# Joining two products over the parts of x in two of four feed forwards, with the norm at the output

## What was changed

The two parts of x, and of the hidden activations, become halves of one tensor. In feed forwards 1 and 3 (`PAIRED`) one product of 512 columns multiplies the rounded weights with both parts, into both halves of a PSUM bank; the rest of the weights still meets the rounded x in 256 columns, in the first half. VectorE adds the halves with `tensor_reduce`. Gate is then multiplied with the inverse norm as before, up isn't: the output of the feed forward is multiplied with it in `add_h`. The last pair of row blocks of the output (`k` 6 and 7) is not joined.

```diff
-        xh = sb("xh", [P, KC, T], F32R)
-        xl = sb("xl", [P, KC, T], F32R)
-        ah = sb("ah", [P, FC, T], F32R)
-        al = sb("al", [P, FC, T], F32R)
+        xx = sb("xx", [P, 2, KC, T], F32R)
+        aa = sb("aa", [P, 2, FC, T], F32R)
+        xh, xl, ah, al = xx[:, 0], xx[:, 1], aa[:, 0], aa[:, 1]
...
-                    e.matmul(ps[:, 0:n1 - n0], hi[:, k, :], x.hi[:, k0 + j, n0:n1], start=first and j == 0, stop=False)
-                    e.matmul(ps[:, 0:n1 - n0], hi[:, k, :], x.lo[:, k0 + j, n0:n1], start=False, stop=False)
+                    if pair:
+                        e.matmul(ps.rearrange("p (a n) -> p a n", a=2), hi[:, k, :], x.pair[:, :, k0 + j, n0:n1],
+                                 start=first and j == 0, stop=False)
+                    else:
+                        e.matmul(ps[:, 0:n1 - n0], hi[:, k, :], x.hi[:, k0 + j, n0:n1], start=first and j == 0, stop=False)
+                        e.matmul(ps[:, 0:n1 - n0], hi[:, k, :], x.lo[:, k0 + j, n0:n1], start=False, stop=False)
                     i = e.matmul(ps[:, 0:n1 - n0], lo[:, k, :], x.hi[:, k0 + j, n0:n1], start=False,
                                  stop=last and j == len(ks) - 1)
...
-                            product(ps, x, n0, T, k0, p == 0, p == parts - 1)
+                            product(ps, x, n0, T, k0, p == 0, p == parts - 1, None, stage in PAIRED and j < 3)
...
-                        chunk(key, "D", x, n0, T)
+                        chunk(key, "D", x, n0, T, 0, None, f in PAIRED)
...
             def add_h(stage, k, n0):
                 key = (stage, "o", k)
                 w.wait_ge(*lin.full(key))
+                if stage in PAIRED:
+                    ps, t, at = lin.bank(key), tmp[4 + k % 2][:, 0:TQ], 14 * PAIRED.index(stage) + 2 * k
+                    if k < 6:
+                        e.tensor_reduce(t, ps.rearrange("p (a n) -> p n a", a=2), AX, ALU.add).then_inc(s_half, 1)
+                        w.wait_ge(s_half, at + 1)
+                        e.tensor_tensor(t, t, rbc[:, NM:T], ALU.mult).then_inc(s_half, 1)
+                        w.wait_ge(s_half, at + 2)
+                    else:
+                        e.tensor_tensor(t, ps[:, 0:TQ], rbc[:, NM:T], ALU.mult).then_inc(s_half, 1)
+                        w.wait_ge(s_half, 14 * PAIRED.index(stage) + k + 7)
+                    e.tensor_tensor(h[:, k, NM:T], h[:, k, NM:T], t, ALU.add).then_inc(lin.empties(key, "D"), 1)
+                    return
...
+                def sums(key, t):
+
+                    w.wait_ge(*lin.full(key))
+                    e.tensor_reduce(t, lin.bank(key).rearrange("p (a n) -> p n a", a=2), AX, ALU.add).then_inc(
+                        lin.empties(key, "D"), 1)
+                    w.wait_ge(*lin.emptied(key))
+
                 def gate(c):
-                    scaled((f, "g", c), tmp[2 * c % 6][:, 0:n], n0)
+                    t = tmp[2 * c % 6][:, 0:n]
+                    if f in PAIRED:
+                        sums((f, "g", c), t)
+                        e.tensor_tensor(t, t, rbc[:, n0:T], ALU.mult).then_inc(s_gsum, 1)
+                    else:
+                        scaled((f, "g", c), t, n0)
 
                 def product(c):
                     t = tmp[2 * c % 6][:, 0:n]
                     w.wait_ge(s_silu, FC * f + c + 1)
-                    scaled((f, "u", c), t, n0)
-                    w.wait_ge(*lin.emptied((f, "u", c)))
+                    if f in PAIRED:
+                        sums((f, "u", c), t)
+                    else:
+                        scaled((f, "u", c), t, n0)
+                        w.wait_ge(*lin.emptied((f, "u", c)))
                     e.tensor_tensor(t, t, tmp[(2 * c + 1) % 6][:, 0:n], ALU.mult).then_inc(s_prod, 1)
```

More of the change, by code:

```diff
@@ L31 @@
 BIG = 1.0e30
+PAIRED = (1, 3)
 EPS = 1.0e-6
@@ L97, with __init__ @@
 class Split:
-    def __init__(self, hi, lo, s_hi, s_lo, base=0):
-        self.hi, self.lo, self.s_hi, self.s_lo, self.base = hi, lo, s_hi, s_lo, base
+    def __init__(self, pair, s_hi, s_lo, base=0):
+        self.pair, self.hi, self.lo = pair, pair[:, 0], pair[:, 1]
+        self.s_hi, self.s_lo, self.base = s_hi, s_lo, base
 def build(nc, A, out):
@@ L426, in build @@
         s_gx = sem("s_gx")
-        s_xh, s_xl, s_sq, s_ssq, s_rbc = (
-            [sem(f"{n}{i}") for i in range(9)] for n in ("s_xh", "s_xl", "s_sq", "s_ssq", "s_rbc"))
-        s_silu, s_prod, s_fh, s_fl = (sem(n) for n in ("s_silu", "s_prod", "s_fh", "s_fl"))
+        s_xh, s_xl, s_sq, s_ssq = ([sem(f"{n}{i}") for i in range(9)] for n in ("s_xh", "s_xl", "s_sq", "s_ssq"))
+        s_rbc = sem("s_rbc")
+        s_silu, s_prod, s_fh, s_fl, s_gsum, s_half = (
+            sem(n) for n in ("s_silu", "s_prod", "s_fh", "s_fl", "s_gsum", "s_half"))
         s_gz, s_gv0, s_gact, s_gdve, s_gkd, s_gsq, s_ginv, s_gO, s_gsilu, s_gmul, s_gyh, s_gyl = (
@@ L456, in norm_x @@
         def norm_x(i):
-            return Split(xh, xl, s_xh[i], s_xl[i])
+            return Split(xx, s_xh[i], s_xl[i])
         def ffn_y(i):
[L460 to L469, removed]
+            return Split(aa, s_fh, s_fl, FC * i)
+        y_gla = Split(aa, s_gyh, s_gyl)
+        y_dsa = Split(aa, s_dyh, s_dyl)
+        y_ret = Split(aa, s_ryh, s_ryl)
+        y_mla = Split(aa, s_myh, s_myl)
+        x_c = Split(aa[:, :, 8:10, :], s_dch, s_dcl)
+        x_k = Split(aa[:, :, 0:8, :], s_xkh, s_xkl)
+        x_ck = Split(aa[:, :, 8:12, :], s_xch, s_xcl)
+        x_cq = Split(aa[:, :, 12:18, :], s_xqh, s_xql)
         unit_end = []
@@ L477, in _, with product @@
             n_mm = n_ax = 0
-            def product(ps, x, n0, n1, k0=0, first=True, last=True, part=None):
+            def product(ps, x, n0, n1, k0=0, first=True, last=True, part=None, pair=False):
                 nonlocal n_mm
@@ L497, in product, with chunk @@
                     unit_end.append(n_mm)
-            def chunk(key, by, x, n0, n1, k0=0, part=None):
+            def chunk(key, by, x, n0, n1, k0=0, part=None, pair=False):
                 ps = lin.take(w, key, by)
-                product(ps, x, n0, n1, k0, True, True, part)
+                product(ps, x, n0, n1, k0, True, True, part, pair)
                 lin.filled[key] = n_mm
@@ L921, in _ @@
                 for c in range(4):
-                    chunk((3, "gu"[c // 2], 2 * j + c % 2), "D", x, NM, T)
+                    chunk((3, "gu"[c // 2], 2 * j + c % 2), "D", x, NM, T, 0, None, True)
                     if j == 0 and c == 1:
@@ L930, in _ @@
                         ps = lin.take(w, key, "D") if p == 0 else lin.bank(key)
-                        product(ps, y, NM, T, 8 * p, p == 0, p == 2)
+                        product(ps, y, NM, T, 8 * p, p == 0, p == 2, None, j < 3)
                         lin.filled[key] = n_mm
@@ L1011, in silu @@
                 def silu(c):
-                    w.wait_ge(*lin.emptied((f, "g", c)))
+                    if f in PAIRED:
+                        w.wait_ge(s_gsum, FC * PAIRED.index(f) + c + 1)
+                    else:
+                        w.wait_ge(*lin.emptied((f, "g", c)))
                     if FC * f + c >= 3:
@@ L1468, in inverse @@
                 w.wait_ge(*aux.emptied(("n", i)))
-                e.reciprocal(rbc[:, n0:T], rbc[:, n0:T]).then_inc(s_rbc[i], 1)
-                w.wait_ge(s_rbc[i], 1)
+                e.reciprocal(rbc[:, n0:T], rbc[:, n0:T]).then_inc(s_rbc, 1)
+                w.wait_ge(s_rbc, i)
             def add_h(stage, k, n0):
@@ L1934, in _ @@
                     w.wait_ge(s_rms, 1)
-                    e.reciprocal(rbc[:, :], rbc[:, :]).then_inc(s_rbc[4], 1)
-                    w.wait_ge(s_rbc[4], 1)
+                    e.reciprocal(rbc[:, :], rbc[:, :]).then_inc(s_rbc, 1)
+                    w.wait_ge(s_rbc, 4)
                     e.tensor_tensor(r_cs, cst[:, C_COSR:C_COSR + T], rbc[:, :], ALU.mult).then_inc(s_rcs, 1)
```

## The computation

```python
def swiglu(h, w_in, w_out):
    gate, up = jnp.split(h @ w_in, 2, axis=-1)
    return (jax.nn.silu(gate) * up) @ w_out

h = h + swiglu(rmsnorm(h, norm_ffn[i]), ffn_w_in[i], ffn_w_out[i])
```

## The kernel as it stood

| | before |
|---|---|
| median of 3 runs | 1415.61 us (1412.5 to 1415.8) |
| profiled execution | 1415.73 us, span 1413.9 us |
| granted TensorE clock, mean | 0.996 |
| TensorE busy | 1389.2 us (98%) |
| VectorE busy | 953.6 us (67%) |
| ScalarE busy | 691.1 us (49%) |
| GpSimd busy | 281.4 us (20%) |
| HBM traffic | 229.57 MB, mean 162 GB/s |

### Its profile

How to read it: one execution, slowest core, us unless ns; L and a number is a source line. 1 busy time by engine, 2 the same in 40 slices (tenths; PEclk the granted TensorE clock), 3 DMA queues, 4 the chain that set the end, 5 groups by cost and what they waited for, 6 DMA issues and landing times.

```text
span 1413.9 us, 26908 instructions
## 1 busy us (share of the span) xinstructions
PE 1389.2 (98%) x11056; PEld 1368.9 (97%) x11056; DVE 953.6 (67%) x1519; ACT 691.1 (49%) x1131; POOL 281.4 (20%) x273
## 2 busy tenths in 40 slices
PE   7999999999999999999999999999999999999998
PEld 7989999999999999999999999999999999999997
DVE  5668766655786867667666776766557775866653
ACT  5555544443654544544333564544444555544442
POOL 1014100022144100032234554000024302200021
PEclk9999999999999999999999999999999999999999
DMA  7424556555432655555444454555455552455551
GB/s 236 150 90 149 174 164 197 190 183 174 149 120 90 229 179 180 168 191 185 143 139 136 133 177 158 175 177 179 164 169 162 156 179 90 144 193 193 180 185 62
DMA packets 225489, 229.57 MB, mean 162 GB/s; under 512 B 13576, under 2 KB 218632, under 8 KB 225368
## 3 DMA queue, kind: packets, MB, share of 16 engines
q1 hardware_dynamic: 224432, 225.98, 49.2%
q10 hardware_dynamic: 936, 1.87, 0.6%
HBM read 226.51 MB, written 1.33 MB: 161 GB/s over the span
## 4 chain that ended last, share of the span: by engine, by line
PE 92%; DVE 5%; ACT 1%; issue 1%; POOL 0%; DMA 0%; POOLq 0%; DVEq 0%; ACTq 0%
PE ps L490 27%; PE ps L492 27%; PE ps L491 27%; DVE ul L1453 1%; PE ps L728 1%; PE ps L802 1%; PE ps L570 1%; PE ps L540 1%; PE ps L542 1%; PE ps L541 1%; PE ps L564 1%; PE ps L717 1%; PE ps L792 1%; PE ps L638 1%; DVE xl L1459 1%
## 5 line engine op out<-in xcount | busy, mean ns | idle before, releaser
L962 ACT ACTIVATE uh<-raw 128x1024 fp32r<-128x1024 f32 (+4 forms) x455 | 448.8, 994 | 513.1 <-PE ps L492 468.7
L1453 DVE TENSOR_TENSOR ul<-raw,uh 128x1024 fp32r<-128x1024 f32 (+4 forms) x455 | 532.1, 1175 | 157.2 <-PE ps L492 122.5
L490 PE MATMUL ps<-xh,uh 128*128 128x272 f32 (+1 forms) x2160 | 628.5, 291 | 3.1 <-DVE ul L1453 2.3
L492 PE MATMUL ps<-xh,ul 128*128 128x272 f32 (+1 forms) x2160 | 618.2, 286 | 0.0
L491 PE MATMUL ps<-xl,uh 128*128 128x272 f32 (+1 forms) x2160 | 616.3, 285 | 0.0
L490 PEld LDWEIGHTS ps<-xh,uh 128*128 128x128 f32 x2160 | 407.3, 189 | 8.7 <-issue 5.8
L491 PEld LDWEIGHTS ps<-xl,uh 128*128 128x128 f32 x2160 | 406.8, 188 | 1.2
L492 PEld LDWEIGHTS ps<-xh,ul 128*128 128x128 f32 x2160 | 407.4, 189 | 0.0
L490 PE MATMUL ps<-ah,uh 128*128 128x272 f32 (+1 forms) x1104 | 319.5, 289 | 3.0 <-ACT ah L1098 2.7
L492 PE MATMUL ps<-ah,ul 128*128 128x272 f32 (+1 forms) x1104 | 315.0, 285 | 0.0
L491 PE MATMUL ps<-al,uh 128*128 128x272 f32 (+1 forms) x1104 | 314.7, 285 | 0.0
(11 more groups left out here) (246 smaller groups left out, 1181.3 us busy)
## 6 DMA issues: line engine op xcount, KB each, us to landing
raw<-in_ffn_w SPq DMA_DIRECT2D x60, 1024.0 KB, 5.2
raw<-in_ffn_w_in SPq DMA_DIRECT2D x44, 1024.0 KB, 5.2
raw<-in_ret_w_in SPq DMA_DIRECT2D x24, 1024.0 KB, 5.2
raw<-in_ffn_w_out SPq DMA_DIRECT2D x16, 1024.0 KB, 4.9
raw<-in_gla_w_in SPq DMA_DIRECT2D x12, 1024.0 KB, 5.5
raw<-in_ret_w_o SPq DMA_DIRECT2D x8, 1024.0 KB, 5.0
raw<-in_dsa_w_in SPq DMA_DIRECT2D x7, 1024.0 KB, 5.1
raw<-in_ffn_w_out SPq DMA_DIRECT2D x8, 768.0 KB, 4.2
```

What stands on the lines that cost most here:

```text
L490: e.matmul(ps[:, 0:n1 - n0], hi[:, k, :], x.hi[:, k0 + j, n0:n1], start=first and j == 0, stop=False)
L492: i = e.matmul(ps[:, 0:n1 - n0], lo[:, k, :], x.hi[:, k0 + j, n0:n1], start=False, stop=last and j == len(ks) - 1)
L962: i = e.activation(unit_hi(u)[:, :, cols], a, ACT.Copy)
L1453: i = e.tensor_tensor(unit_lo(u)[:, :, cols], a, unit_hi(u)[:, :, cols].bitcast(F32), ALU.subtract)
```

## A guess before measuring

The prediction took TensorE to bound both changed feed forwards: 1415.6 us, less 11 for 968 joins, plus 1 for VectorE's added multiplications at the ends, gives 1405.6 us. It predicted 1405.5 us, range 1400 to 1413.

## Measured

The kernel needs nearly the same time, 0.19% less.

The changed kernel takes 1411.14 us (median of 20 runs, 1410.14 to 1413.11); the kernel before took 1413.76 us in 20 runs beside it (1412.41 to 1416.34). The ratio is 0.9981, 95% interval 0.9974 to 0.9987: 1.8 to 3.7 us less, where 10 were forecast. The profiled execution took 1412.0 us, with a span of 1409.1 us and a mean granted clock of 0.996.

A forecast was written before the change was run, and what follows sets the result against it.

The forecast's parts named there:

- VectorE's new work: Per gate and up channel, two reductions replace two 0.42 us operations, plus one multiplication: 5.0 us of TensorE's 5.5, fitting narrowly.
- the fixed part of a product: Time per TensorE product that does not grow with its columns: 4 to 12 ns, taken as 11.6, saved by each join.
- the loss at the ends: One more 0.42 us VectorE multiplication after the last product of each feed forward: about 1 us together.
- TensorE bounds both feed forwards: In both changed feed forwards a gain must come from TensorE, busy every microsecond read in the last; VectorE about two thirds.
- a feared 1.2: VectorE's reduction over two distant halves at half rate, 1.2 us; channel 6.1 us, end near 1430 us; slower had chance 0.10.
- the outcome within 0.3%: Whole kernel's time within 0.3% of the time before: chance 0.10, beside faster 0.80 and slower 0.10.

## Looking back

### Why the prediction was wrong, point by point

The main cause: joining two products of 256 columns saves about 4 ns, and 11.6 were forecast. With the joined product taken apart into two, and VectorE's new work, the buffers and the waits all kept, the kernel took 1414.94 us; joined it takes 1411.14. That is 3.8 us for 968 joins, 3.9 ns each, where 11 us were forecast. By the traces, the four stages with joins (gate and up, and the output, of both feed forwards) give 4.3 us, 382.4 against 378.1.

**The step that failed was the size of the fixed part of a product.** The prediction read 118.3 ns for 256 columns and 125.5 for 272, put the fixed part at 4 to 12 ns, and then took the upper end by counting 256 columns at the 2.4 GHz level as 106.7 ns. The granted clock was indeed 1.00, but these products do not take a column at that rate. A ladder of products, put behind the last product of the changed kernel, measured 117, 125, 175 and 232 ns for 256, 272, 384 and 512 columns: 0.449 ns a column from 256 to 512, and 2 ns at no columns; 0.446 and 4 from 272 to 512, where the other engines were idle. Sixteen columns for 7.2 ns, the slope of the two rows that the prediction had in hand, were the better guide, though it is read from starts given to 0.01 us: 256 x 7.2 / 16 = 115 ns, which leaves 3 ns, not 11.6. The prediction's own lower end of 4 ns would have given 3.9 us, 2.9 with the loss at the ends.

The rate belongs to the 4-byte operands (weights and moving columns changed type together): 2-byte products in the same ladder took 109 and 216 ns. The Trainium skill, in TensorE: Matmul & The Clock Gate, section "Back-to-back issue gap", gives N / 2.4 + 2.5 ns on a warm array for the gap of an isolated product, by estimate 109.2 and 215.8 ns for 256 and 512 columns; the 2-byte rungs agree, though each of their products has a weight load of its own. Its fixed part, 2.5 ns, is near the 2 to 4 that the ladder leaves. For the 4-byte products of this kernel the measurement decides: 117 and 232 ns. Why a 4-byte column takes 0.03 ns longer was not tried and stays open.

**That TensorE bounds both feed forwards was right.** It showed no pause after the change in the stretches read, at clock 1.00, and the stage of gate and up of the last feed forward went from 127.0 to 125.3 us.

**That VectorE's new work fits was right.** It was put at 5.0 us of 5.5 per channel, 91%; the profile shows 17.2 to 17.6 us of 20, 86 to 88%, and 19.65 at the head of the stage. The reduction took 691 ns, against an estimate of 0.66 us and a feared 1.2. With VectorE's old work put back beside the joined products, the second halves left unread, the stage took 125.4 us and the kernel 1411.19: no gain, so no time was lost there.

**The loss of about 1 us at the ends was half right.** The end of the kernel has one more multiplication in the chain of waits, 0.46 us. After the earlier feed forward nothing comparable shows: the stage behind it went from 181.7 to 181.8 us. With the joins undone and VectorE's new work kept, the kernel was 1.1 us over the one before, interval 0 to 2.5.

**No other culprit was found.** Reading one unbroken run of 512 columns, which are then other columns of x than the feed forward needs, left the distance at 232 ns and the kernel at 1409.90 us; the jump between the two halves costs 3 to 4 ns in the ladder, and at most about 1 us could be seen in the kernel. A sum from the traces alone: the four stages with joins are 4.1 us shorter than before, the end 0.5 us longer, so 3.6 us less, against 1.8 to 3.7 us by the runs. With 11.6 ns a join and 1 us at the ends, 10 were forecast.

**That 1411.14 us lies well within the stated 1400 to 1413 is in part luck.** The forecast started from 1415.6 us, the median of 3 runs; 20 runs beside the changed kernel gave 1413.76, and with the measured saving of 2.6 us the start of the forecast would have led to 1413.0, the upper end. What came, 0.19% less, is the outcome within 0.3%, which had been given a chance of 0.10.

### What to carry to other kernels

Joining two TensorE products that stream the same columns saves only what does not grow with the columns, here 2 ns (output) to 5 ns (gate and up) of 118; to size it, take the slope between two column counts of the same type in the trace, and do not put a nominal clock in place of the measured column rate. When two rows allow a range for a term and the whole forecast hangs on it, both ends have to be priced and given their chance: here the lower one, 4 ns a join, meant some 3 us less, and outcomes within 0.3% had been given 0.10.

### What the runs showed of the hardware that was not expected

- At granted clock 1.00, with the other engines idle, TensorE took 0.446 ns for a column of 4-byte operands (125 ns for 272 columns, 232 for 512) and 0.418 ns for one of 2-byte operands (109 ns for 256, 216 for 512).
- Its weight loads are recorded with 188 ns for 4-byte weights and 98 ns for 2-byte ones. With a 4-byte load for each, products of 272 columns still started 125 ns apart, so the record of a load is not its price.
- With the other engines idle, a moving operand in two distant runs of 256 columns took 236 ns in place of 232 (medians); in the feed forwards both took 232.
- A fall of the granted clock to 0.50 for 3.4 us, behind waits of 1.6 and 0.5 us of TensorE, cost 1.6 us: the mixer's stretch around it took 77.1 us, and 75.6 for the same products in the kernel with the joins undone, which had the same waits and no fall there.
